# Seven DRAM-to-DRAM state copies, issued by ScalarE through a hardware queue in place of GpSimd

### What is the reference?

```python
kc = jnp.concatenate([state_k_win, kd_s], axis=1)
vc = jnp.concatenate([state_v_win, vd_s], axis=1)
...
return (...
        kc[:, n_buf + T - keep_s:], vc[:, n_buf + T - keep_s:])
```

### What was edited?

The seven copies of the prompt attention stage leave GpSimd's program and stand ahead of ScalarE's first activation of that stage. A DMA that ScalarE issues goes through a hardware queue; one of GpSimd's goes through the software queue. GpSimd waited for the counts before it issued them, ScalarE does not. The copies count on a semaphore of their own (one that counted 16 for an earlier load), and the last wait of the program is split accordingly.

```diff
-        ON_FROM = {"kw_in": ("x_in_1", 16)}
+        ON_FROM = {"kw_in": ("x_in_1", 16), "first_moved": ("x_in_2", 16)}
...
-        def move_state(pool, n, piece=0, pieces=1):
+        def move_state(eng, n, piece=0, pieces=1, moved="window_moved"):
             b = n // 2
             to, frm = ((k_win_sample, state_k_win), (v_win_sample, state_v_win))[n % 2]
             size = (WIN - DT) // pieces
             at = piece * size
-            pool.dma_start(to[b].rearrange("w h d -> w (h d)")[at:at + size, :].rearrange("(a g) c -> g a c", a=STRIDE),
+            eng.dma_start(to[b].rearrange("w h d -> w (h d)")[at:at + size, :].rearrange("(a g) c -> g a c", a=STRIDE),
                            frm[b].rearrange("w h d -> w (h d)")[DT + at:DT + at + size, :].rearrange("(a g) c -> g a c", a=STRIDE))\
-                .then_inc(sem("window_moved"), 16)
+                .then_inc(sem(moved), 16)
...
         @part("pool")
         def _(pool):
             pool.wait_ge(sem("counts_in"), 2 * 16)
-            for n in range(MOVED):
-                move_state(pool, n)
             pool.wait_ge(sem("v_sb_out"), 2 * 16)
...
+            for n in range(MOVED):
+                move_state(act, n, moved="first_moved")
             log_part(0)
             for h in range(H):
...
             sp.wait_ge(sem("y_out"), NT * 16)
-            sp.wait_ge(sem("window_moved"), (MOVED + (2 * DB - MOVED) * PIECES) * 16)
+            sp.wait_ge(sem("first_moved"), ON_FROM["first_moved"][1] + MOVED * 16)
+            sp.wait_ge(sem("window_moved"), (2 * DB - MOVED) * PIECES * 16)
```

### What did one profiled run look like?

The page is one execution under the profiler, slowest core; times in us unless marked ns, Lnnn a source line. Parts: engine busy times, 40 slices in busy tenths (PEclk is TensorE's granted clock), DMA queues, the critical chain, the costliest instruction groups (busy, mean ns, idle before and its releaser), DMA issues.

```text
span 2281.7 us, 37648 instructions
## 1 busy us (share of the span) xinstructions
PE 2109.0 (92%) x13465; PEld 1747.0 (77%) x13465; DVE 1456.8 (64%) x3055; ACT 891.7 (39%) x1335; POOL 495.1 (22%) x533
## 2 busy tenths in 40 slices
PE   7998996898986899989997899999999999999995
PEld 7997774454453699557686799998999989999894
DVE  4152432233332466899895787777777777777777
ACT  3223843445453322336464233333333333333331
POOL 0002000112123221000002433333333333333330
PEclk9999997999998799999998999999999999999998
DMA  3234934967796996333466998999999999989981
GB/s 123 93 94 158 332 116 163 351 222 251 258 327 197 332 320 210 103 102 152 179 236 255 340 350 304 313 319 318 311 307 308 319 320 308 309 308 321 317 283 67
DMA packets 245316, 570.11 MB, mean 250 GB/s; under 512 B 31539, under 2 KB 110036, under 8 KB 243538
## 3 DMA queue, kind: packets, MB, share of 16 engines
q1 hardware_dynamic: 157042, 295.68, 37.9%
q0 software_dynamic: 88160, 272.90, 34.3%
HBM read 529.73 MB, written 105.12 MB: 278 GB/s over the span
## 4 chain that ended last, share of the span: by engine, by line
PE 80%; DVE 9%; ACT 4%; DMA 2%; issue 2%; SPq 1%; POOL 0%; POOLq 0%; ACTq 0%; DVEq 0%
PE psum L2126 22%; PE psum L2117 17%; PE psum L405 8%; PE psum L1621 5%; PE psum L1900 5%; PE psum L2107 4%; PE psum L1923 3%; PE psum L1122 2%; PE psum L1011 2%; PE psum L1049 1%; PE psum L1022 1%; PE psum L1067 1%; DVE gate_table L1849 1%; PE psum L724 1%; DMA sample<-in_cache_v_sb_dram 1%
## 5 line engine op out<-in xcount | busy, mean ns | idle before, releaser
L2126 PE MATMUL psum<-expert_parts 128*128 128x512 f32 x2304 | 550.3, 394 | 0.8 <-DVE expert_parts L2245 0.8
L2126 PEld LDWEIGHTS psum<-expert_parts 128*128 128x128 f32 x2304 | 426.7, 189 | 87.2 <-DVE expert_parts L2245 1.8
L2117 PE MATMUL psum<-h_parts,expert_parts 128*128 128x384 f32 x2304 | 444.6, 341 | 2.9 <-DVE expert_parts L2240 1.5
L2117 PEld LDWEIGHTS psum<-h_parts,expert_parts 128*128 128x128 f32 x2304 | 403.1, 189 | 10.9 <-issue 1.8
L2187 ACT ACTIVATE expert_parts<-peer 128x1024 fp32r<-128x1024 f32 x128 | 135.8, 1061 | 360.3 <-PE psum L2126 330.5
L2240 DVE TENSOR_TENSOR expert_parts<-psum,expert_parts 128x512 fp32r<-128x512 f32 x192 | 132.8, 691 | 146.6 <-ACT expert_parts L2181 146.6
L2283 DVE SCALAR_TENSOR_TENSOR kept<-experts,kept 128x1024 f32<-128x1024 f32 x160 | 204.9, 1281 | 8.6 <-DMA experts<-in_peer_v_dram,kept 3.0
L2092 POOL DMA_INDIRECT experts<-in_peer_v_dram,kept x160 | 189.7, 1185 | 70.1 <-issue 47.5
L1900 PE MATMUL psum<-h_whole,gate_table 128*128 128x384 f32 x512 | 180.6, 496 | 10.5 <-ACT gate_table L1952 10.5
L405 PE MATMUL psum<-projection_parts 128*128 128x256 f32 (+1 forms) x1440 | 174.6, 283 | 3.8 <-DVE projection_parts L511 3.8
L405 PEld LDWEIGHTS psum<-projection_parts 128*128 128x128 f32 (+1 forms) x1440 | 170.7, 175 | 5.9 <-issue 3.9
(11 more groups left out here) (288 smaller groups left out, 2935.3 us busy)
## 6 DMA issues: line engine op xcount, KB each, us to landing
peer<-in_peer_v_dram SPq DMA_DIRECT2D x128, 512.0 KB, 4.9
peer<-in_peer_u_dram SPq DMA_DIRECT2D x96, 512.0 KB, 5.5
attention<-in_cache_k_sb_dram SPq DMA_DIRECT2D x128, 256.0 KB, 5.4
sample<-in_cache_v_sb_dram POOLq DMA_DIRECT2D x128, 256.0 KB, 4.9
gates_dram<-gate_table SPq DMA_DIRECT2D x12, 2048.0 KB, 7.0
experts<-gates_dram SPq DMA_DIRECT2D x32, 768.0 KB, 6.7
out_dram<-in_state_v_win_dram POOLq DMA_DIRECT2D x20, 1022.0 KB, 22.9
kept<-in_peer_u_dram SPq DMA_DIRECT2D x32, 512.0 KB, 3.4
```

Source lines behind the costliest of these rows:

```text
L2117: last = pe.matmul(bank(6)[:, 0:ND], lhsT=u_t[s][:, a, k, :], rhs=h1_r[:, b, k, 0:ND], start=(k == 0 and n == 0), stop=(k == KD - 1 and n ...
L2126: last = pe.matmul(bank(2 * t + half), lhsT=weight[s][:, a, t * P:(t + 1) * P], rhs=v_r[s][:, b, half * 512:(half + 1) * 512], start=(firs ...
```

### How fast was the old version?

| what | before |
|---|---|
| time, median of 3 | 2284.56 us (2283.13 to 2289.3) |
| time of the profiled execution | 2283.45 us |
| span of the profiled execution | 2281.7 us |
| TensorE busy | 2109.0 us, 92% of the span |
| VectorE busy | 1456.8 us, 64% |
| ScalarE busy | 891.7 us, 39% |
| GpSimd busy | 495.1 us, 22% |
| transfers on the software queue | 272.90 MB |
| transfers on the hardware queues | 295.68 MB |

### What was predicted before the run?

The prediction took the stage to be bound by a chain between VectorE, ScalarE and TensorE, not by transfers. To 2284.6 us it added 72 (68 for ScalarE's late start, some 4 for counts load and TensorE): 2357 us, range 2284 to 2380.

### Did it help?

New time over old: 1.0328, so slower.

The kernel became slower: 2360.96 us (median of 4 runs, 2354.57 to 2364.07) against 2285.98 us for the kernel before in the same runs. The ratio is 1.0328, with a 95% interval of 1.0303 to 1.0352, so 75.0 us are lost. The profiled execution, the slowest of the four, took 2364.07 us, with a span of 2362.3 us; before they were 2283.45 and 2281.7 us, so the two profiled spans lie 80.6 us apart.

What follows compares the result with a forecast made beforehand.

Steps and rivals of the forecast that it cites:

- slower as the likeliest side: Whole kernel: slower by over 0.3% was given 0.69, within 0.3% 0.27, faster by over 0.3% 0.04.
- the late start: ScalarE's start in the prompt attention stage: near 281 us in place of 212.8, 68 us on the chain.
- The step that the issuer is held once the queue is full: ScalarE's seven issues: the queue accepts only what it has room for, so ScalarE is held until all but 3 to 4 MB moved.
- The length of the hold: ScalarE at its seven issues: 88 us for 29.3 MB at 331 GB/s, less about 11, so 77 us after 204.
- room for 1,500 to 1,900 rows: ScalarE's hardware queue: estimated rows it accepts, 3 to 4 MB, against 14,308 rows in the seven copies.
- Some 4 us more for a counts load that shares the engines and a TensorE that has stood still: Prompt attention stage: some 4 us beyond the 68, for the counts load sharing engines and TensorE having stood still.
- The rival, an issuer that the queue does not hold, at 2287 us: ScalarE's issues: done in 3 us, counts about 3 us later, 2287 us; no own chance, within 0.3% had 0.27.

### Why was the prediction right?

The forecast was 2357 us, in a range of 2284 to 2380, and slower as the likeliest side; the kernel took 2360.96 us. The mechanism that it named is the one that the runs show. Its terms were not all of the right size: the forecast put 68 us on the late start, where 74.9 were seen, and 4 us on the rest, and that the time came within 4 us owes something to errors of opposite sign.

**The main cause.** The seven copies were moved ahead of ScalarE's first activation of the prompt attention. ScalarE stands for 83.6 us in seven DMA issue instructions that precede its first activation of the stage, because the hardware queue takes a copy's rows only as earlier ones are moved. 8.7 us of that fall into time in which ScalarE would have waited for VectorE anyway; the other 74.9 us delay the chain between VectorE, ScalarE and TensorE, which has nothing else to do. With the same copies issued by SyncE through a hardware queue the kernel took 2284.67 us, ratio 1.0002 to before, although SyncE was held 80.7 us in turn; there the stage waits for nothing that SyncE has left to do. With only three of the copies issued by ScalarE and the rest left out, ScalarE was free at 234.2 us and the kernel took 2308.54 us.

**The step that the issuer is held once the queue is full: right.** It was read before the change from two 1 MB loads issued back to back, of which one took 2.9 us to issue where a lone one takes 0.37. In the kernel after, the first copy took 1.45 us to issue and each of the others 12.3 to 15.8 us. At 330 GB/s the 4.19 MB of a copy take 12.7 us: an issue lasts about as long as one copy's data. The hold is not the work of preparing a row, for the first 2,044 rows were taken in 1.45 us.

The trace of the kernel before has a nearer case, which the prediction did not use. There GpSimd, on the software queue, made six of the seven issues in 7.4 us and the seventh only 80.4 us later, when the six copies had landed, though its program has no wait between them:

```profile
217.83 1.23 POOL L571 DMA_DIRECT2D out_dram<-in_state_v_win_dram  x1
299.48 1.22 POOL L571 DMA_DIRECT2D out_dram<-in_state_k_win_dram  x1 [80.42 <-issue]
```

So an issuer was held before the change too, at no cost, because the stage waits for nothing else of GpSimd's there. The change put such a hold on an engine for which the stage does wait.

The Trainium skill says in "Perfetto Trace Analysis", section "DMA Instruction — HWDGE (DVE, Sync)", that the profiled length of such an issue ends only when all descriptors are generated, and that the data engines start earlier if more are generated than the buffer holds. This trace agrees: the issues last 12 to 16 us when a backlog is there, 1.45 us when not. In "DMA: Bandwidth & Descriptors", section "Issuing engines are not separate DMA queues", the Trainium skill calls the sequencer's time to start a DMA "usually small relative to the DMA itself". Here the measurement decides otherwise: 83.6 us of ScalarE's time for 29.3 MB, which need 88.8 us at 330 GB/s.

**The length of the hold: 77 us forecast, 83.6 measured.** Two sizes were off, with opposite signs. The queue was thought to have room for 1,500 to 1,900 rows, 3 to 4 MB; it held some 2,800 to 3,350, 5.7 MB at the last issue. And the other transfers that start with the stage were left out of the sum: 2.89 MB on SyncE's queue and 1.12 MB on the software queue, 12 us at this rate. With both, (29.3 + 4.0 - 5.7) MB at 330 GB/s are 83.6 us. The bytes and the rate are counted in the same trace, so this says where the two errors lie and is no test of the sum.

**"Some 4 us more for a counts load that shares the engines and a TensorE that has stood still": not borne out as a term.** The first part was nothing: the counts landed as before, 6.6 us after their issue. For the second the runs give no settled size. The median loss is 75.0 us, and the late start of 74.9 us, read in the profiled execution, covers it. In that execution, the slowest of four, the stage after the hold took 5.9 us longer as well: 0.5 us in the stick-breaking part, where TensorE restarts, some 1.1 in the dilated part, and 4.3 at the stage's end, where the same 94 matmuls ran at a granted clock of 0.66 in place of 0.84. How much of the 5.9 us the other executions had is not known. A TensorE that has stood still does not bring them by itself: with the copies in long stretches ScalarE started 24.6 us late, TensorE had stood still too, and the rest of the stage took 151.9 against 150.9 us. The end was 2.9 us longer there too, at a granted clock of 0.71, but the stick-breaking part was 1.7 us shorter. Why the clock is granted at other places in one case than in the other was not tried.

**The rival, an issuer that the queue does not hold, at 2287 us: refuted for these copies, and instructive where it holds.** With the same bytes in 28 stretches per copy ScalarE was free after 4.9 us. The kernel still took 2310.21 us, for a reason that the rival had priced at 3 us: the counts, in shorter packets beside long ones, took 31.7 us to land. The Trainium skill, in "DMA: Bandwidth & Descriptors", section "Queues, rings and completion order", says that a data engine drains a whole packet of one queue before it switches to another's. This run fits it: until VectorE started at 235.8 us, ScalarE's queue had moved 9.42 MB in 176 packets and SyncE's 1.09 MB in 304, and the load took 25.1 us longer than beside 2 KB rows. That the length of the packets alone is the reason was not tried.

### What carries over to other kernels?

In these kernels a DMA issue through a hardware queue was cheap (1.45 us) only while the queue had room for its pieces, some 3,000 rows; beyond that the issuing engine stood until the backlog had moved. So a bulk copy of thousands of rows belongs to an engine that has nothing to do meanwhile (here SyncE, at 1.0002 of the time before, or GpSimd, which was held 80.4 us on the software queue without harm), not to one in the chain. To price such an issue, take all bytes in flight less what the queue holds over the rate of the stretch, and subtract the engine's idle time at that place. Longer pieces made the issues short, 4.9 us for seven, but a smaller load that the chain waits for then took 31.7 us in place of 6.6.

### What was not expected of the hardware?

- The two hardware queues did not hold each other. While ScalarE stood in its second issue (205.51 to 221.30), SyncE made three issues from 205.32 on in 2.61 us, the time that they took before the change.
- The software queue took more at once than the hardware queue: six copies, 12,264 rows, in 1.2 to 1.3 us each, before GpSimd was held for 80.4 us ahead of the seventh. It let go when the six copies had landed, and not at a backlog of thousands of rows. In a later stage it took 13 quarters, 6,643 rows, before it held GpSimd for 47.0 us, so a fixed number of rows does not describe its room; what it counts was not tried. The rate was the same, 331 against 330 GB/s.
- The first copy's data hardly moved at first: from 204 to 211 us ScalarE's queue had moved 0.08 MB and SyncE's 1.12 MB, and the counts were not late. In long stretches ScalarE's queue moved 2.09 MB in the same time. What orders the two was not tried.
